# An expert loop in 32-row chunks over four column groups, sums kept in PSUM, and another order of weight requests

## What was changed

A chunk has at most 32 rows. Where two groups of 64 PE columns worked at a time, there are now four groups of 32, each of which makes 256 gate and 256 up columns in gate/up, or a half of the width and one half of the products in down. The elementwise tiles are half as large. The scattered rows are summed in four PSUM banks that stay open over the whole loop, in place of DVE's addition into SBUF, and the closing steps read those banks. The queue asks for the down weights of expert e ahead of the gate/up weights of expert e, which are asked for as those of e-1 come free. The slots are the same. The diff is cut to its core; indices, tile sizes and names follow from it elsewhere.

```diff
-CAP = 64
+CAP = 32
+REST = 64
...
             def down(e, parity, i):

-                at, half, rest = dn_slot(parity, i)[0], i // 2, i % 2
-                src = w_dn[0, e, half * BANK:(half + 1) * BANK, :].rearrange("(p i) n -> p (i n)", i=4)
-                sp.dma_start(slot_at(at), src[:, rest * SLOT_W:(rest + 1) * SLOT_W]).then_inc(unit_in[at], 16)
+                at = dn_slot(parity, i)[0]
+                src = w_dn[0, e, 2 * i * P:2 * (i + 1) * P, :].rearrange("(p i) n -> p (i n)", i=2)
+                sp.dma_start(slot_at(at), src).then_inc(unit_in[at], 16)
...
             sp.wait_ge(s["base_ready"], 2)
             gate_up_after(1)
-            with sp.Fori(1, EXPERTS // ROUND) as rnd:
+            with sp.Fori(1, EXPERTS // ROUND - 1) as rnd:
                 for r in range(ROUND):
+                    down_after(rnd * ROUND + r, r)
                     gate_up_after(rnd * ROUND + r)
-                    down_after(rnd * ROUND + r, r)
+            down_after(EXPERTS - 2, 0)
+            gate_up_after(EXPERTS - 2)
+            gate_up_after(EXPERTS - 1)
+            down_after(EXPERTS - 1, 1)
...
             def gather(g):

                 pe.wait_ge(m["pick_ready"], g + 1)
                 for t in range(TT):
-                    for h in range(2):
-                        last = mm(ps[CAP * h:CAP * h + CAP, GATHER, :], pick[:, t, :],
-                                  x_sb[:, t, h * BANK:(h + 1) * BANK], start=(t == 0), stop=(t == TT - 1))
+                    for q in range(4):
+                        last = mm(ps[32 * q:32 * q + 32, GATHER, 0:256], pick[:, t, :],
+                                  x_sb[:, t, q * 256:(q + 1) * 256], start=(t == 0), stop=(t == TT - 1))
                 last.then_inc(m["gathered"], 1)
...
-            outs = [(ps[CAP * h:CAP * h + CAP, bank, :], (2 * bank + h) * BANK)
-                    for bank in (GATE, UP) for h in range(2)]
+            def both(w, q):
+
+                return w.rearrange("p (b f) -> p b f", b=2)[:, :, q * 256:(q + 1) * 256]
+
+            def hidden(q):
+
+                return ps[32 * q:32 * q + 32, HIDDEN, :].rearrange("s (b f) -> s b f", b=2)

             def biases():

-                for o, c0 in outs:
-                    mm(o, esel, bgu_parts[:, c0:c0 + BANK], start=True, stop=False)
+                for q in range(4):
+                    mm(hidden(q), esel, both(bgu_parts, q), start=True, stop=False)
...
+                for i in range(2):
+                    last = nc.tensor.transpose(ps[:, GATHER, 256 + i * P:256 + (i + 1) * P], xt[:, i * P:(i + 1) * P], ident)
                 last.then_inc(m["xt_turned"], 1)
...
             def scatter(n, end=False):

                 pe.wait_ge(m["ye_ready"], n + 1)
                 pe.wait_ge(m["pickT_ready"], n + 1)
-                pe.wait_ge(m["acc_ready"], n + 1)
                 for t in range(TT):
                     for h in range(2):
-                        last = mm(ps[:, TURN + 2 * t + h, :], pickT[CAP * h:CAP * h + CAP, t * P:(t + 1) * P],
-                                  ye[CAP * h:CAP * h + CAP, :], start=True, stop=True)
+                        last = mm(ps[:, SUM + 2 * t + h, :], pickT[REST * h:REST * h + REST, t * P:(t + 1) * P],
+                                  ye[REST * h:REST * h + REST, :], start=False, stop=True, skip_group_check=True)
                     if end and t == 0:
                         last.then_inc(s["half_scattered"], 1)
                 last.then_inc(m["scattered"], 1)
...
                 for kk in range(GU_UNITS):
                     at, in_mixer = gu_slot(kk)
                     pe.wait_ge(unit_in[at], 16 * (in_mixer + 1) + 16 * e)
-                    for o, c0 in outs:
-                        last = mm(o, xg[:, kk % 4, (kk // 4) * CAP:(kk // 4 + 1) * CAP], slot_at(at)[:, c0:c0 + BANK],
+                    for q in range(4):
+                        last = mm(hidden(q), xg[:, kk % 2, (kk // 2) * CAP:(kk // 2 + 1) * CAP], both(slot_at(at), q),
                                   start=False, stop=(kk == GU_UNITS - 1))
                     last.then_inc(m["gu_used"], 1)
...
                 pe.wait_ge(m["act_ready"], g + 1)
-                pe.wait_ge(m["acc_ready"], g + 2)
-                for i in range(4):
+                for i in range(2):
                     last = nc.tensor.transpose(ps[:, TURN, i * P:(i + 1) * P], act_sb[:, i * P:(i + 1) * P], ident)
                 last.then_inc(m["turned"], 1)
...
                 for u in range(DN_UNITS):
                     at, in_mixer = dn_slot(parity, u)
                     pe.wait_ge(unit_in[at], 16 * (in_mixer + 1) + 16 * e)
-                    half, rest = u // 2, u % 2
-                    for r in range(2):
-                        lhs = actT[:, 2 * rest + r, half * CAP:(half + 1) * CAP]
-                        for h in range(2):
-                            last = mm(ps[CAP * h:CAP * h + CAP, DOWN, :], lhs,
-                                      slot_at(at)[:, r * D + h * BANK:r * D + (h + 1) * BANK],
-                                      start=(u == 0 and r == 0), stop=(u == DN_UNITS - 1 and r == 1))
+                    for h in range(2):
+                        for i in range(2):
+                            to = REST * h + CAP * i
+                            last = mm(ps[to:to + CAP, DOWN, :], actT[:, i, u * CAP:(u + 1) * CAP],
+                                      slot_at(at)[:, i * D + h * BANK:i * D + (h + 1) * BANK],
+                                      start=(u == 0), stop=(u == DN_UNITS - 1))
                     last.then_inc(m["dn_used"], 1)
...
+            clear_sums()
...
+                link(A(merged[:, t, :], y_sum[:, t, :], ACT.Square, accum_out=stat[:, 6 + t:7 + t]))
...
-            def accumulate(n):
-
-                dve.wait_ge(m["scattered"], n + 1)
-                dve.wait_ge(m["acc_ready"], n + 1)
-                V.tensor_tensor(yacc[:, :, :], yacc[:, :, :],
-                                ps[:, TURN:8, :].rearrange("p (t h) n -> p t (h n)", t=TT), ALU.add)\
-                    .then_inc(m["acc_ready"], 1)
```

More of the change, by code:

```diff
@@ L30 @@
                       ("band0", len(WINDOWS) * SEQ), ("band1", len(WINDOWS) * P), ("before", P),
-                      ("slot", CHUNKS * P), ("expert", EXPERTS), ("row_of", EXPERTS + 1), ("before_e", EXPERTS + 1), ("passed", CHUNKS - 1),
+                      ("slot", CHUNKS * CAP), ("expert", EXPERTS), ("row_of", EXPERTS + 1), ("before_e", EXPERTS + 1), ("passed", CHUNKS - 1),
                       ("chunk", LIST)):
@@ L135, in build @@
         rank = sb("rank", [P, TT, EXPERTS + 1])
-        nchunk = sb("nchunk", [EXPERTS, 4])
+        nchunk = sb("nchunk", [EXPERTS, CHUNKS])
         over_by = sb("over_by", [EXPERTS, LIST])
@@ L156, in build @@
         band1 = k("band1").rearrange("p (g t) -> p g t", t=P)
-        slot = k("slot").rearrange("p (c s) -> p c s", s=P)
+        slot = k("slot").rearrange("p (c s) -> p c s", s=CAP)
         gates = area[:, :].rearrange("p (t n) -> p t n", t=TT)
@@ L179, in build @@
         h2T = vu.rearrange("p t n -> p (t n)").rearrange("p (b t) -> p b t", t=SEQ)
-        yspread, yacc = vu, merged
+        yspread = vu
         hot = area[:, 1408:1664].rearrange("p (t r e) -> p t r e", t=TT, r=TOP_K)
         hotg = area[:, 1664:1920].rearrange("p (t r e) -> p t r e", t=TT, r=TOP_K)
-        pick = area[:, 0:128].rearrange("p (t s) -> p t s", t=TT)
+        pick = area[:, 0:TT * CAP].rearrange("p (t s) -> p t s", t=TT)
         pickg = area[:, 128:384].rearrange("p (t s) -> p t s", t=TT)
[L186 to L191, removed]
+        xg = area[:, 384:640].rearrange("p (i r) -> p i r", i=2)
+        xg_m = area[:, 640:896].rearrange("p (i r) -> p i r", i=2)
+        g_min, g_sig = area[:, 1408:1664], area[:, 1920:2176]
+        u_clip, g_act, act_sb = area[:, 2432:2688], area[:, 2944:3200], area[:, 3456:3712]
+        actT = area2[:, 3072:3328].rearrange("p (i r) -> p i r", i=2)
+        xt = area2[:, 0:256]
         pickT = area2[:, 4096:4352]
@@ L200, in build @@
         x2T_ps = ps[:, 0:4, :].rearrange("p (t k) (b n) -> p t (k b) n", t=TT, n=P)
-        GATE, UP, GATHER, DOWN, TURN, XTURN = range(6)
+        HIDDEN, TURN, GATHER, DOWN, SUM = range(5)
+        y_sum = ps[:, SUM:8, :].rearrange("p (t h) n -> p t (h n)", t=TT)
         const_in, rows_in, x_in, poolw_in, router_in, bias_in = map(
@@ L442, in keep_busy @@
                 for _ in range(products):
-                    mm(ps[:, GATHER, :], ident, x_sb[:, 0, 0:BANK], start=True, stop=True)
+                    mm(ps[:, TURN, :], ident, x_sb[:, 0, 0:BANK], start=True, stop=True)
             def spread_over(n, bank):
@@ L639, in _ @@
             for t in range(TT):
-                last = mm(ps[0:EXPERTS, 4, 0:1], mask[:, t, :], ones[:, 0:1], start=(t == 0), stop=(t == 1))
+                last = mm(ps[0:EXPERTS, TURN, 0:1], mask[:, t, :], ones[:, 0:1], start=(t == 0), stop=(t == 1))
             last.then_inc(s["count_done"], 1)
```

(117 more changed lines are left out.)

16 lines of the change are left out of this document (4 added, 12 removed).

## What the kernel has to compute

```python
def moe(h, router_w, router_b, w_gu, b_gu, w_dn, b_dn):
    logits = xt @ router_w + router_b            # xt: 256 x 1024, logits: 256 x 32
    top_v, top_i = lax.top_k(logits, TOP_K)      # TOP_K = 4
    gates = jax.nn.softmax(top_v, axis=-1)
    ...
    def expert_block(args):                      # xb: the token rows of expert e
        gu = xb @ w_gu[e] + b_gu[e]              # 1024 -> 2048
        gate, up = jnp.split(gu, 2, axis=-1)
        gate = jnp.minimum(gate, SWIGLU_LIMIT)
        up = jnp.clip(up, -SWIGLU_LIMIT, SWIGLU_LIMIT)
        act = (up + 1.0) * gate * jax.nn.sigmoid(SWIGLU_ALPHA * gate)
        return act @ w_dn[e] + b_dn[e]           # 1024 -> 1024
    ...                                          # times the gate, summed into the token's row
```

## Where the time went without the edit

| what | value |
|---|---|
| time, median of 3 runs | 1215.36 us (1215.01 to 1217.42) |
| the profiled execution's own time | 1208.89 us |
| its span in the profile | 1207.3 us |
| PE busy | 1089.7 us (90%) |
| DVE busy | 413.7 us (34%) |
| ACT busy | 221.0 us (18%) |
| read from HBM | 455.08 MB |
| rate in most slices of the expert loop | 422 GB/s |
| the chain that ended last | PE 51%, DMA 22%, DVE 11%, SP queue 9%, ACT 5% |
| chunks (adds of a chunk's scattered rows to the sum) | 33 |
| one 64-row chunk to the next, where the chain stays on the engines | 27.6 us |

### Profiler output for the unedited kernel

How to read it: one execution, slowest core, us unless ns; L and a number is a source line. 1 busy time by engine, 2 the same in 40 slices (tenths; PEclk the granted TensorE clock), 3 DMA queues, 4 the chain that set the end, 5 groups by cost and what they waited for, 6 DMA issues and landing times.

```text
span 1207.3 us, 14555 instructions
## 1 busy us (share of the span) xinstructions
PE 1089.7 (90%) x5111; PEld 443.3 (37%) x5112; DVE 413.7 (34%) x557; ACT 221.0 (18%) x310; POOL 91.4 (8%) x30
## 2 busy tenths in 40 slices
PE   4888988789999999999999999999999999999996
PEld 1766756533333333332233223332323333333332
DVE  0576777632223222222222222222222222222324
ACT  2667634500100000001001000001000000010002
POOL 0146643100000000000000000000000000000000
PEclk8899999999999999999999999999999999999999
DMA  8977753787999999999999999999999997999993
GB/s 338 397 287 290 252 215 153 306 340 296 422 422 422 422 422 422 422 422 422 422 422 422 423 422 422 422 422 422 422 422 422 422 422 280 422 422 422 422 421 154
DMA packets 71560, 456.35 MB, mean 378 GB/s; under 512 B 8182, under 2 KB 9178, under 8 KB 19226
## 3 DMA queue, kind: packets, MB, share of 16 engines
q1 hardware_dynamic: 69024, 453.15, 91.7%
q10 hardware_dynamic: 2522, 3.01, 0.8%
HBM read 455.08 MB, written 1.05 MB: 378 GB/s over the span
## 4 chain that ended last, share of the span: by engine, by line
PE 51%; DMA 22%; DVE 11%; SPq 9%; ACT 5%; issue 2%; DVEq 0%
PE ps L706 23%; DMA late<-in_w_gu 18%; PE ps L731 14%; SPq L328 9%; DVE w_lo L1128 4%; PE ps L693 3%; DMA ring<-in_w_gu 2%; DVE area L1311 2%; DVE area L1308 1%; DVE area L1305 1%; PE ps L717 1%; ACT area L999 1%; DMA ring<-in_ada_w 1%; ACT area L1003 1%; PE ps L491 1%
## 5 line engine op out<-in xcount | busy, mean ns | idle before, releaser
L706 PE MATMUL ps<-ring,area 128*64 128x512 f32 x1848 | 418.6, 598 | 20.1 <-DMA ring<-in_w_gu 16.9
L706 PEld LDWEIGHTS ps<-ring,area 128*64 128x64 f32 x1848 | 127.7, 137 | 300.7 <-issue 238.8
L1334 DVE TENSOR_TENSOR merged<-merged,ps 128x2048 f32<-128x2048 f32 x33 | 75.5, 2287 | 372.5 <-PE ps L693 372.5
L999 ACT ACTIVATE area<-area 128x512 f32<-128x512 f32 x33 | 20.8, 630 | 568.4 <-DVE area L1305 568.4
L1305 DVE TENSOR_SCALAR area<-ps 128x512 f32<-128x512 f32 x33 | 22.8, 692 | 288.5 <-PE ps L706 288.5
L1128 DVE TENSOR_TENSOR w_lo<-ring,w_hi 128x1024 fp32r<-128x1024 f32 x42 | 106.1, 2552 | 40.7 <-ACT w_hi L846 40.7
L731 PE MATMUL ps<-late,area 128*64 128x512 f32 x512 | 113.4, 595 | 5.2 <-ACT area L1003 5.2
L1065 POOL TENSOR_TENSOR vu<-merged,spread 128x1024 f32<-128x1024 f32 x1 | 2.4, 2351 | 980.3 <-DVE merged L1389 980.3
L706 PE MATMUL ps<-late,area 128*64 128x512 f32 x264 | 63.1, 599 | 9.3 <-DMA late<-in_w_gu 9.3
L693 PE MATMUL ps<-ye,area 64*128 64x512 f32 x272 | 67.6, 615 | 0.7 <-issue 0.7
L731 PE MATMUL ps<-area 128*64 128x512 f32 x272 | 62.1, 598 | 5.6 <-ACT area L1003 5.6
(11 more groups left out here) (219 smaller groups left out, 971.5 us busy)
## 6 DMA issues: line engine op xcount, KB each, us to landing
ring<-in_w_gu SPq DMA_DIRECT2D x224, 1024.0 KB, 25.4
late<-in_w_dn SPq DMA_DIRECT2D x64, 1024.0 KB, 25.9
late<-in_w_gu SPq DMA_DIRECT2D x32, 1024.0 KB, 26.2
area<-in_w_dn SPq DMA_DIRECT2D x32, 1024.0 KB, 25.9
ring<-in_ada_w SPq DMA_DIRECT2D x24, 1024.0 KB, 7.1
const<-in_w_dn SPq DMA_DIRECT2D x16, 1024.0 KB, 27.1
vu<-in_w_dn SPq DMA_DIRECT2D x16, 1024.0 KB, 27.4
ring<-in_w_in SPq DMA_DIRECT2D x14, 1024.0 KB, 9.4
```

The lines of the kernel that those rows point to most:

```text
L706: last = mm(o, xg[:, kk % 4, (kk // 4) * CAP:(kk // 4 + 1) * CAP], slot_at(at)[:, c0:c0 + BANK], start=False, stop=(kk == GU_UNITS - 1))
L1334: V.tensor_tensor(yacc[:, :, :], yacc[:, :, :], ps[:, TURN:8, :].rearrange("p (t h) n -> p t (h n)", t=TT), ALU.add)\
```

## Measured

The kernel now needs 1.8% more time.

The changed kernel takes 1238.69 us (median of 4 runs, 1232.04 to 1243.33) where the kernel before takes 1215.18 us. The ratio over the runs is 1.0183, with a 95% interval of 1.0151 to 1.0214 (the two medians alone divide to 1.0193): slower, within the range that was forecast and 3.3 us under its point.

A forecast was written before the change was run, and what follows sets the result against it. The weight stream was taken to bound the expert loop. Stream end 1185.7 less 10.4, plus 49 (14 x 3.5), 16, 5 and 13.5 gave 1259 us; 1231 with restarts hidden, so 1242 was predicted, range 1203 to 1275.

The forecast's parts named there:

- The first chunk's tail: At a two-chunk expert, from last gate/up landing to first freed slot: unit, activation, transpose and copy, down, next unit, about 8.4 us.
- The restart of the stream: At each two-chunk expert, the weight stream starting again after its wait costs up to 5 us more, taken as 2 us.
- the other side: In the expert loop, units asked for ahead hide every restart, only long experts stall: about 1205 us; faster was given 0.16.
- The clock term: In first chunks' tails at two-chunk experts, about half begin at half clock, adding 1.5 us on average.
- the three-chunk expert: The one expert expected to go from two chunks to three was put at 16 us in the sum.
- The 5 us for the chance that expert 0 has two chunks: At the loop's first expert, whose weights wait already, 5 us were added in case it has two chunks.
- The end: After the last weight unit lands, the rest of the kernel was expected to take 13.5 us.

## Afterwards

### Why the kernel got slower, and where the prediction was right

The main cause is that the 32-row limit makes thirteen more chunks, 46 in place of 33, and that an expert's gate/up slots come free only in its last chunk. At each such expert the weight stream, which sets the pace, breaks off. The twelve experts with two chunks lost 34.9 us of stream, 2.9 us each, and the one with three lost 17.9 us where it had lost 10.4 with two chunks of 64. Against this, a gap of 9.5 us near 280 us in the kernel before is gone, and the end follows the last landing 8.8 us sooner. By these figures the expert loop is 24.1 us longer; from its first gate/up product to the end it measured 23.8 us more. With every expert held to one chunk of 32 rows the changed kernel took 1191.02 us in place of 1238.69, and its stream ran at 422 GB/s without a break. That the late release of the slots sets the size of a stall is read from the traces; no run gave the weights more slots.

Point by point:

- That the weight stream bounds the loop, and a faster chunk gains nothing for an expert with one chunk, held. With one chunk each, the kernel before took 1199.53 us and the changed one 1191.02 us, and most of the 8.5 us is one gap near 280 us, at the first experts, which cost 7.4 us of stream.
- That 13 to 15 experts would take two chunks was one or more too many: 12 do. One takes three, as said.
- The first chunk's tail, from the landing of the expert's last gate/up unit to the request for its first free slot, was put at 8.4 us. It was 8.7 to 8.9 us at full clock and 9.7 to 10.7 us where the clock had fallen.
- The restart of the stream was put at 2 us net for each of these experts. Where the tail ran at full clock the stall was 2.4 us on average (six experts of the changed kernel), though the slot was asked for some 8.8 us after the landing and the four down units asked for ahead last 9.9. So the other side, that those units hide every restart, did not hold. Across the runs a break cost 2.4 to 4.9 us more than the time between the end of the requested units and the next request, and 5.6 at one.
- The clock term failed in size. It said that half of the tails begin at half clock, and added 1.5 us for each of the experts on average. The mechanism is there: six of the twelve tails did, and ahead of expert 15 a unit takes 1.93 us at half clock and 1.11 us at full clock. But those six lost 3.4 us on average and the other six 2.4, which is 0.5 us over all twelve and not 1.5. Products that nothing reads, which held the granted clock at 1.00 around those experts, took 0.55 us on average off the stalls of those six. The kernel as a whole did not gain: it took 1253.62 us against 1249.48 us with the loop merely written out, as the same products raised the stall of expert 1 from 3.3 to 12.1 us. Restart and clock together were put at 3.5 us and measured 2.9. The Trainium skill ("TensorE: Matmul & The Clock Gate", section "The HAM clock gate (the "warmup" mystery)") says that the array runs at 1.2 GHz when idle and at 2.4 GHz once busy. The traces show the two levels, with 1.93 and 1.11 us for the same unit; but PE was not idle when the clock fell ahead of that unit: it worked 1.07 us of every 2.48.
- For the three-chunk expert 16 us were expected, 17.9 measured. The 5 us for the chance that expert 0 has two chunks were void: it has one.
- The end was put at 13.5 us behind the last landing; it is 12.9. Before it was 21.7, since PE ran some 9 us behind the stream after its break.
- Not foreseen: the gap of 9.5 us near 280 us in the kernel before, which shrinks to 3.2 us, and that the profiled execution of before entered the loop at a higher clock. Ahead of the loop the changed kernel took 8.0 us more in the profiles, only about 2 of them for the products that zero the banks. The 9.5 and the 8.0 us nearly cancel.

The sum in the prediction was 1259 us and its point was moved to 1242 because some of the restarts might be hidden. None was found hidden. That the point came within 3.3 us is in part luck: the 17 us taken off stand for two experts fewer (7 us), smaller stalls at the twelve (7 us), and the 5 us for expert 0. The sum by measured terms is 1175.3 (where the stream of the kernel before would have ended without its break near 1000 us) - 9.5 (gap near 280 us gone) + 34.9 + 17.9 + 12.9 + 8 (entry) = 1239.5, against a span of 1239.1.

The new order of requests works against the loss. With gate/up asked for first, as before, the changed kernel took 1281.88 us, since the first chunk's down then waits for units that come behind gate/up. Down asked for first, put into the kernel before by itself, gives 1221.20 us, a ratio of 1.0028 (1.0015 to 1.0040): it fills 7.6 us of the gap near 280 us, but puts four down units more, 9.9 us, ahead of the gate/up units of the expert with over 64 rows, and behind that expert PE and not the stream sets the pace.

PE's work for a chunk did fall as the narrower groups promise. Down went from 7.09 to 3.64 us a chunk, for half the rows, and PE's busy time from 1089.7 to 996.3 us.
What stays open: what the clock is worth by itself in the whole kernel, why writing out TensorE's loop over the experts cost 10.8 us, and why one stall grew at full clock.

### What to carry to other kernels

Where a stream of weights sets the pace, ask of a smaller tile how many more passes it makes over a weight set, and when the slots come free in the last of them; PE's busy time does not tell. The stall at such a set is the time from the last landing to the first slot's release, less what is still asked for, plus a restart, here of 2.4 to 4.9 us in all breaks but one. Asking first for weights that have free slots covers a part: it was worth 43 us with 32-row chunks and nothing with 64-row chunks, where those weights came ahead of ones that PE needed sooner. Before two profiles are subtracted, compare a stretch that the change does not touch.

### What was not expected of the hardware

The clock at the entry of the loop differs from one execution to the next in the same code: the router products took 4.20 us in one profile of the kernel before and 6.67 us in its profile with one chunk for each expert, with the same instructions (granted clock 0.71 and 0.50 from 230 to 235 us), and the first gate/up product came at 245.5 and 252.4 us. A stream that runs at 422 GB/s lost time even where the next request came before the requested units were due to end: in the changed kernel a slot asked for 9.7 us after a landing, with 9.9 us of units still to come, cost 2.7 us. At another break the request came at 723.23 us, and the rate was 0 up to 724 us, 90 GB/s in the next microsecond and 434 in the one after.
